# Loading a value table shifted by one row: one copy of 128 rows, or one of 127 rows and one of a single row

## The chip, the cores and the metric

The kernel runs on one core of one Trainium2 chip. The metric is the device time of one execution in microseconds (us). The kernel before was run three times: 3166.93, 3168.73 and 3172.19 us, median 3168.73.

## The reference

The program computes two transformer blocks over 1024 tokens of width 1024, in float32. The part that the change touches is one branch of the second block, a stick-breaking attention with 8 heads of 64 columns. For a query q and the keys before it:

```python
z = einsum('bhqd,bhkd->bhqk', qb, kh) * (dh ** -0.5)
causal = key_pos[None, :] < q_pos[:, None]
log_keep = where(causal, -softplus(z), 0.0)
log_after = cumsum(log_keep, axis=3, reverse=True) - log_keep
w = where(causal, exp(log_sigmoid(z) + log_after), 0.0)
out = einsum('bhqk,bhkd->bhqd', w, vh)
```

The weight of a key is what is left of a stick before that key minus what is left after it. So the sum over keys of weight times value can be written as a sum of "what is left" times the step from one value row to the row before it. The kernel uses that: instead of forming the weights it forms the steps `v[k-1] - v[k]` once for each pair of heads, and the matrix products run with the steps.

## The kernel before, in words

The second block's attention stage (in the code `att2`) takes 64 units in the order of `UNITS`: 32 of branch 0 (a banded softmax attention), then 32 of branch 1 (the stick-breaking attention). A unit is one pair of heads `p` (0 to 3) and one block `t` of 128 queries, for the two heads of the pair. In branch 1 a pair has 8 units, in the order t = 6, 7, 4, 5, 2, 3, 0, 1: units 32 to 39 are pair 0, 40 to 47 pair 1, 48 to 55 pair 2, 56 to 63 pair 3. Two units form a group `g`.

TensorE (PE) makes the scores of a unit (L3459, and a mask product L3468), ScalarE (ACT) turns them into "kept" shares (L3544), VectorE (DVE) makes the running product along the keys (L3647, `left`), TensorE transposes the result (L3480), ScalarE or VectorE copies it out (L3555, L3656), and TensorE multiplies it with the values and the steps (L3500). TensorE works two units ahead with its scores: in one turn of its loop it issues `scores(u + 2)`, the transposes of unit u, and half of the value products of the group before.

Each engine runs its instructions in the order in which they are written. Loads of this stage are issued by GpSimd (POOL) in `pool_att2`, on its own DMA queue, also in written order: every second unit the queries of a group (`load_queries`, L3704, issued once the scores of group g-2 are made, into one of two buffers), and at the units 10, 18, 26, 34, 42 and 50 the keys and values of a pair (`load_pair`, L3251 and L3252). For the pairs of branch 1 the load of the shifted values follows at once (`load_steps`, L3712): row r of the buffer `d` (the names in the trace call it Sc, since it lies in a part of the buffer of that name) has to hold value row r-1, and row 0 has to hold zero. The values lie in memory as `scr_v`, tiled as `[branch, tile t, row in the tile, column]`; in the chip's memory row r of tile t lies on partition r at place t.

The DVE routine `steps(p)` runs at the units 30, 38, 46 and 54: it waits for the shifted values, clears row 0 (L3632), subtracts the values (L3634), and then prepares the values of the last row (L3636). Behind it in VectorE's order stand the running products of the next unit, for which TensorE's transposes wait.

Of the kernel before, what the change touches and what calls it, by code (L numbers as in the profile page):

```python
# [9 lines left out]
ALU = mybir.AluOpType  # L10
# [449 lines left out]
def blk(i, n=128):  # L460
    return slice(i * n, (i + 1) * n)
# [2896 lines left out]
NU = len(UNITS)  # L3358
# [3 lines left out]
def span(br, t):  # L3362
    lo = max(0, t - 4) if br == 0 else 0
    return lo, (t + 1 - lo) * 128

def slot(u, hh):

    return (2 * u + hh) % NS

def score_at(u):

    return 512 * (u % 2) if span(UNITS[u][0], UNITS[u][2])[1] <= 512 else 0
# [30 lines left out]
def turned(k, u, x):  # L3405
    return (k.att2.dve if k.turns_att2[u][x][4] == "dve" else k.att2.act).at("turn", u, x)
# [9 lines left out]
def values_bank(g):  # L3416

    return 6 + g % 2 if g < NG // 2 else 6

def value_sums(g):

    br, p, t = UNITS[2 * g]
    if br:
        left, right = slice(0, 128), slice(128, 256)
        if t == 0:
            return [(0, left, True, True, True), (0, right, False, True, False), (1, right, True, False, True)]
        return ([(kb, slice(0, 256), False, kb == 0, False) for kb in range(t)]
                + [(t, left, True, False, True), (t, right, False, False, False), (t + 1, right, True, False, True)])
    kbs = range(max(0, t - 4), t + 2)  # L3430
    cols = {kb: slice(128 if kb > t else 0, 128 if kb == t - 4 else 256) for kb in kbs}
    order = [t] + [kb for kb in kbs if kb != t]
    return [(kb, cols[kb], True, kb == t, kb == order[-1]) for kb in order]

def v_steps(k, p):

    return k.Sc[:, 5 * (1 - p % 2), :].rearrange("p (t n) -> p t n", t=8)

def pe_att2(k, e, free):
    s, PS = k.att2, k.PS

    def claim(b):
        for x in free[b]:
            e.wait_ge(*x)

    def scores(u):
        br, p, t = UNITS[u]
        lo, n = span(br, t)  # L3450
        pn, g, at = 4 * br + p, u // 2, score_at(u)
        e.wait_ge(*k.in_pair[pn % 2].at(pn, 1))
        e.wait_ge(*k.in_q[g % 2].at(g))
        for a in range(0, n, 512):
            w = min(512, n - a)
            for hh in range(2):
                b, r = 2 * hh + (at + a) // 512, slice(64 * hh, 64 * hh + 64)
                claim(b)
                x = e.matmul(PS[:, b, 0:w], k.q2[r, g % 2, blk(t % 2)], k.k2[r, pn % 2, lo * 128 + a:lo * 128 + a + w],  # L3459
                             start=True, stop=br == 0 or a + w < n)  # L3460
                free[b] = [s.dve.at("max", u, hh) if br == 0 else s.act.at("keep", u, hh)]
                if br == 0 and a + w == n:
                    x.then_inc(*s.pe.mark("s", u, hh))
        if br:
            e.wait_ge(*k.proj2.act.at("mask"))
            c = at + n - 128
            for hh in range(2):
                e.matmul(PS[:, 2 * hh + c // 512, c % 512:c % 512 + 128], k.identr[:, :], k.maskr[:, :], start=False, stop=True).then_inc(*s.pe.mark("s", u, hh))  # L3468

    def turn(u, xs):  # L3470
        br, p, t = UNITS[u]
        for x in xs:
            if x >= len(k.turns_att2[u]):
                continue
            heads, c, w, b, eng = k.turns_att2[u][x]
            claim(b)
            for i, hh in enumerate(heads):
                e.wait_ge(*(s.act.at("exp", u, hh) if br == 0 else s.dve.at("left", u, hh)))
                for q in range(w):
                    y = e.transpose(PS[:, b, blk(w * i + q)], k.E2[:, slot(u, hh), blk(c + q)], k.ident[:, :])  # L3480
            y.then_inc(*s.pe.mark("turn", u, x))
            free[b] = [turned(k, u, x)]

    def values_of(g, half):
        br, p, t = UNITS[2 * g]
        pn, b = 4 * br + p, values_bank(g)
        sums = value_sums(g)
        m = len(sums) // 2
        if half == 0:
            for u in (2 * g, 2 * g + 1):  # L3490
                for x in range(len(k.turns_att2[u])):
                    e.wait_ge(*turned(k, u, x))
            if br:
                e.wait_ge(*s.dve.at("steps", p, 2))
            claim(b)
        for kb, cols, whole, first, last in sums[m:] if half else sums[:m]:
            v = k.v2[:, pn % 2] if whole else v_steps(k, p)
            for hh in range(2):
                r = slice(64 * hh, 64 * hh + 64)
                x = e.matmul(PS[r, b, cols], v[:, kb, r], k.WT2[:, g % 2, hh, kb, cols], start=first, stop=last, skip_group_check=True)  # L3500
        if half == 0:
            return
        free[b] = [s.dve.at("o", g) if br == 0 else s.dve.at("o_lo", g)]
        if br == 0:
            e.wait_ge(*s.dve.at("inv", 2 * g + 1))
            for i in range(2):
                for hh in range(2):
                    c = 2 * hh + i
                    x = e.matmul(PS[64 * hh:64 * hh + 64, b, blk(2 + i)], k.rr[:, g % 2, c:c + 1].to_broadcast([128, 64]), k.ident[:, :],
                                 start=True, stop=True, skip_group_check=True)  # L3510
        x.then_inc(*s.pe.mark("pv", g))

    scores(0)
    scores(1)
    for u in range(NU + 2):
        if u + 2 < NU:
            scores(u + 2)
        if u < NU:
            turn(u, (0, 1))
        if u >= 2:  # L3520
            values_of((u - 2) // 2, u % 2)
        if u < NU:
            turn(u, (2, 3))
    return free
# [74 lines left out]
def dve_att2(k, e):  # L3599
    s, PS, H = k.att2, k.PS, k.H  # L3600
# [26 lines left out]
    def steps(p):  # L3627

        v, d = k.v2[:, p % 2], v_steps(k, p)
        e.wait_ge(*k.in_pair[p % 2].at(4 + p, 1))  # L3630
        e.wait_ge(*k.in_steps[p % 2].at(p))
        e.memset(d[0:1, 0, :], 0.0).then_inc(*s.dve.mark("steps", p, 0))  # L3632
        e.wait_ge(*s.dve.at("steps", p, 0))
        e.tensor_tensor(d, d, v, ALU.subtract).then_inc(*s.dve.mark("steps", p, 1))  # L3634
        e.wait_ge(*s.dve.at("steps", p, 1))
        e.scalar_tensor_tensor(v, v, k.ident[:, 127:128], d, ALU.mult, ALU.add).then_inc(*s.dve.mark("steps", p, 2))  # L3636

    def left(u, hh):
        n, sl = span(1, UNITS[u][2])[1], slot(u, hh)
# [32 lines left out]
    for u in range(NU + 4):  # L3672
        if u < NU and UNITS[u][0] == 0:
            inverse(u)
        if u in (5, 12, 20):
            bias_edges(k, e, (5, 12, 20).index(u) + 1, s.dve)
        if u + 2 < NU and UNITS[u + 2][0] == 0:
            for hh in range(2):
                biased(u + 2, hh)
        if u >= NU // 2 - 2 and u % 8 == 6 and u // 8 - 3 < 4:  # L3680
            steps(u // 8 - 3)
        scan = u + 1 < NU and UNITS[u + 1][0] == 1
        if u >= 4 and u % 2 == 0 and u - 4 < NU and UNITS[u - 4][0] == 1:
            low(u // 2 - 2)
        if scan:
            left(u + 1, 0)
        if u < NU:
            turn(u, (0, 1))
        if scan:
            left(u + 1, 1)  # L3690
        if u < NU:
            turn(u, (2, 3))
        if u >= 4 and u % 2 == 0 and u - 4 < NU and UNITS[u - 4][0] == 0:
            scale(u // 2 - 2)
        if u >= 4 and u % 2 == 1 and UNITS[u - 5][0] == 0:
            low((u - 5) // 2)
# [9 lines left out]

def load_steps(k, e, p):

    rows = k.d_v2.rearrange("b t p n -> (b t p) n")[1023:2047, blk(p)]
    if p == 1:  # L3710
        e.wait_ge(*k.att2.dve.at("max", NU // 2 - 1, 1))
    e.dma_start(v_steps(k, p), rows.rearrange("(t p) n -> p t n", p=128)).then_inc(*k.in_steps[p % 2].mark(p))  # L3712

def pool_att2(k, e):
    for u in range(NU + 2):
        if u % 2 == 0 and u // 2 + 2 < NG:
            load_queries(k, e, u // 2 + 2)
        if u == 2:
            load_pair(k, e, 1)  # L3720
        if u in (2, 4, 6):
            load_bias(k, e, u // 2)
        if u >= 10 and u % 8 == 2 and u // 8 + 1 < 8:
            load_pair(k, e, u // 8 + 1)
            if u // 8 + 1 >= 4:
                load_steps(k, e, u // 8 - 3)
# [517 lines left out]
```

## Time and profile before

| | before |
|---|---|
| median of three runs | 3168.73 us |
| the profiled execution's own time | 3168.73 us |
| its span in the profile | 3166.9 us |
| mean granted TensorE clock | 0.986 |
| TensorE matmuls busy | 97% of the span |
| VectorE busy | 72% |
| ScalarE busy | 40% |
| GpSimd busy | 23% |

The span runs from the first to the last profiled instruction. "Busy" is the share of the span in which an engine had an instruction in work; instructions that issue a DMA show a duration on GpSimd that is the issue's alone, and "to landing" is the time from the issue to the last of its data's arrival. The stage that the change touches lies between 2155 and 2318 us of the span, its second branch from 2173 us on.

### The profile page before, as it was taken

The numbers are of one execution on the slowest core, as the hardware profiler recorded it, in microseconds if no ns is written. First come the engines' busy times: TensorE is split into PE (matmuls) and PEld (weight loads), VectorE is DVE, ScalarE is ACT, GpSimd is POOL, SyncE is SP. The second block draws the span as 40 slices with busy tenths as digits, with TensorE's granted clock in tenths as the row PEclk, the third lists the DMA queues.
The fourth block names the chain that finished last, engine by engine and source line by source line (L and its number), as shares of the span: only waits on it lengthen the run. The fifth ranks groups of instructions, "written<-read, shape, count | busy, mean of one in ns | idle before, by whom it ended". The sixth has DMA issues, their size and how long they took to land.

```text
span 3166.9 us, 37598 instructions
## 1 busy us (share of the span) xinstructions
PE 3066.2 (97%) x14610; PEld 2412.9 (76%) x14610; DVE 2268.3 (72%) x3088; ACT 1274.0 (40%) x2068; POOL 734.5 (23%) x771
## 2 busy tenths in 40 slices
PE   7999998999999899999999999999999989999999
PEld 2577886777887788888877888866677867888787
DVE  6654456985747977778888666666734699999886
ACT  4431114771134433334454333366622444444443
POOL 0202101312111343321001343321123133343101
PEclk9999999999999999999999999999999999999999
DMA  6533362207644222227343335542133422222823
GB/s 217 168 114 141 128 225 104 87 1 252 243 132 150 94 86 81 86 97 281 104 130 121 102 119 171 178 151 63 56 108 115 145 87 82 87 85 73 299 88 112
DMA packets 118874, 408.96 MB, mean 129 GB/s; under 512 B 13768, under 2 KB 16392, under 8 KB 114218
## 3 DMA queue, kind: packets, MB, share of 16 engines
q1 hardware_dynamic: 65626, 200.42, 19.6%
q0 software_dynamic: 53072, 206.14, 18.1%
q8 instruction: 117, 1.92, 0.2%
q14 instruction: 59, 0.48, 0.0%
HBM read 323.60 MB, written 82.90 MB: 128 GB/s over the span
## 4 chain that ended last, share of the span: by engine, by line
PE 84%; DVE 10%; ACT 2%; issue 2%; DMA 2%; SPq 0%; POOL 0%; DVEq 0%; ACTq 0%; POOLq 0%
PE PS L455 23%; PE PS L457 23%; PE PS L456 23%; PE PS L1255 2%; PE PS L3459 2%; PE PS L1295 2%; PE PS L3480 2%; PE PS L3500 2%; DVE HL L411 2%; PE PS L1285 1%; DMA RAW<-in_w_whyp 1%; ACT HL L393 1%; DVE Xp L1110 1%; PE PS L3103 0%; DVE H L750 0%
## 5 line engine op out<-in xcount | busy, mean ns | idle before, releaser
L455 PE MATMUL PS<-H,HL 128*128 128x512 f32 x1920 | 761.3, 397 | 13.7 <-DVE H L3778 7.0
L456 PE MATMUL PS<-H,HL 128*128 128x512 f32 x1920 | 752.5, 392 | 0.0
L457 PE MATMUL PS<-H,HL 128*128 128x512 f32 x1920 | 751.8, 392 | 0.0
L393 ACT ACTIVATE HL<-RAW 128x512 fp32r<-128x512 f32 (+1 forms) x429 | 312.1, 729 | 613.1 <-PE PS L457 560.1
L411 DVE TENSOR_TENSOR HL<-RAW,HL 128x512 fp32r<-128x512 f32 (+1 forms) x429 | 402.9, 940 | 139.6 <-ACT HL L393 131.7
L455 PEld LDWEIGHTS PS<-H,HL 128*128 128x128 f32 x1920 | 363.3, 189 | 102.8 <-issue 18.9
L457 PEld LDWEIGHTS PS<-H,HL 128*128 128x128 f32 x1920 | 363.5, 189 | 76.9
L456 PEld LDWEIGHTS PS<-H,HL 128*128 128x128 f32 x1920 | 363.6, 189 | 76.7 <-issue 2.6
L455 PE MATMUL PS<-HT,HL 128*128 128x512 f32 x720 | 282.8, 393 | 17.7 <-DVE rows L2410 15.5
L457 PE MATMUL PS<-HT,HL 128*128 128x512 f32 x720 | 281.9, 392 | 0.0
L456 PE MATMUL PS<-HT,HL 128*128 128x512 f32 x720 | 281.8, 391 | 0.0
L393 ACT ACTIVATE HL<-SX 128x512 fp32r<-128x512 f32 x180 | 112.9, 629 | 248.7 <-PE PS L457 238.1
L455 PE MATMUL PS<-hsr,HL 128*128 128x512 f32 x464 | 182.1, 392 | 5.9 <-DVE hsr L2524 5.9
L457 PE MATMUL PS<-hsr,HL 128*128 128x512 f32 x464 | 181.5, 391 | 0.0
L456 PE MATMUL PS<-hsr,HL 128*128 128x512 f32 x464 | 181.5, 391 | 0.0
L455 PEld LDWEIGHTS PS<-HT,HL 128*128 128x128 f32 x720 | 136.2, 189 | 49.1 <-DVE HL L411 17.2
L457 PEld LDWEIGHTS PS<-HT,HL 128*128 128x128 f32 x720 | 136.2, 189 | 28.6
L456 PEld LDWEIGHTS PS<-HT,HL 128*128 128x128 f32 x720 | 136.3, 189 | 28.1
L411 DVE TENSOR_TENSOR HL<-SX,HL 128x512 fp32r<-128x512 f32 x180 | 134.0, 747 | 5.2 <-ACT HL L393 2.2
L328 POOL TENSOR_TENSOR SX<-RAW 128x512 f32<-128x512 f32 x56 | 74.0, 1321 | 243.9 <-DVE HL L411 205.1
L335 POOL TENSOR_TENSOR SX<-RAW,SX 128x512 f32<-128x512 f32 x56 | 106.5, 1902 | 93.6 <-DVE HL L411 93.6
L455 PEld LDWEIGHTS PS<-hsr,HL 128*128 128x128 f32 x464 | 87.6, 189 | 24.8 <-issue 6.9
(467 smaller groups left out, 5468.5 us busy)
## 6 DMA issues: line engine op xcount, KB each, us to landing
RAW<-in_w_up SPq DMA_DIRECT2D x100, 512.0 KB, 3.6
RAW<-in_w_down SPq DMA_DIRECT2D x82, 512.0 KB, 3.8
RAW<-in_w_proj SPq DMA_DIRECT2D x48, 512.0 KB, 3.6
scr_hid<-hidr POOLq DMA_DIRECT2D x36, 512.0 KB, 2.9
RAW<-in_w_wmodr SPq DMA_DIRECT2D x32, 512.0 KB, 4.3
HL<-in_w_dfwd POOLq DMA_DIRECT2D x16, 1024.0 KB, 7.0
HL<-in_w_dinv POOLq DMA_DIRECT2D x16, 1024.0 KB, 5.4
RAW<-in_w_wout SPq DMA_DIRECT2D x26, 512.0 KB, 4.4
```

The lines of the kernel that those rows point to most:

```text
L328: e.tensor_tensor(SX[:, 0, :], b[:, 0:512], b[:, 512:1024], ALU.add).then_inc(*signal.mark(j, "s1"))
L335: e.tensor_tensor(SX[:, 2, :], a[:, 512:1024], SX[:, 1, :], ALU.subtract).then_inc(*signal.mark(j, "s4"))
L393: e.activation(part_slot(k, p)[0], src, ACT.Copy).then_inc(*k.high.mark(j, x))
L411: e.tensor_tensor(lo, part_source(k, j, x)[0], hi.bitcast(F32), ALU.subtract).then_inc(*k.low.mark(j, x))
L455: e.matmul(out, lh, rh, start=first, stop=False, skip_group_check=goes_on)
L456: e.matmul(out, lh, rl, start=False, stop=False, skip_group_check=goes_on)
L457: return e.matmul(out, ll, rh, start=False, stop=last, skip_group_check=goes_on)
L1255: x = e.matmul(k.PS[:, 3 * m + c, 0:b - a], k.q1[r, h % 2, blk(t)], k.k1[r, h % 2, a:b], start=True, stop=True)
L1295: x = e.matmul(PS[:, 7, 0:128], k.WT1[:, j % 2, kb, :], k.v1[:, j // 8 % 2, kb, :], start=(kb == 0), stop=(kb == 9))
L3459: x = e.matmul(PS[:, b, 0:w], k.q2[r, g % 2, blk(t % 2)], k.k2[r, pn % 2, lo * 128 + a:lo * 128 + a + w], start=True, stop=br == 0 or a + ...
L3480: y = e.transpose(PS[:, b, blk(w * i + q)], k.E2[:, slot(u, hh), blk(c + q)], k.ident[:, :])
L3500: x = e.matmul(PS[r, b, cols], v[:, kb, r], k.WT2[:, g % 2, hh, kb, cols], start=first, stop=last, skip_group_check=True)
```

## The change

The shifted values were loaded with one copy that starts one row early (row 1023 of both branches laid end to end, so that the first row is the last one of the other branch, and is cleared afterwards by VectorE). Now GpSimd clears row 0 first (L3712 after), then copies rows 0 to 126 of each tile to the partitions 1 to 127 (L3713), and row 127 of the tiles 0 to 6 to partition 0 at the places 1 to 7 (L3714). VectorE's clearing instruction is gone, and its subtraction waits for both copies and for GpSimd's clearing.

```diff
@@ pe_att2, values_of
             if br:
-                e.wait_ge(*s.dve.at("steps", p, 2))
+                e.wait_ge(*s.dve.at("steps", p, 1))
@@ dve_att2, steps
         e.wait_ge(*k.in_pair[p % 2].at(4 + p, 1))
-        e.wait_ge(*k.in_steps[p % 2].at(p))
-        e.memset(d[0:1, 0, :], 0.0).then_inc(*s.dve.mark("steps", p, 0))
+        e.wait_ge(*k.in_steps[p % 2].at(p, 1))
+        e.wait_ge(*s.pool.at("first", p))
+        e.tensor_tensor(d, d, v, ALU.subtract).then_inc(*s.dve.mark("steps", p, 0))
         e.wait_ge(*s.dve.at("steps", p, 0))
-        e.tensor_tensor(d, d, v, ALU.subtract).then_inc(*s.dve.mark("steps", p, 1))
-        e.wait_ge(*s.dve.at("steps", p, 1))
-        e.scalar_tensor_tensor(v, v, k.ident[:, 127:128], d, ALU.mult, ALU.add).then_inc(*s.dve.mark("steps", p, 2))
+        e.scalar_tensor_tensor(v, v, k.ident[:, 127:128], d, ALU.mult, ALU.add).then_inc(*s.dve.mark("steps", p, 1))
@@ load_steps
-    rows = k.d_v2.rearrange("b t p n -> (b t p) n")[1023:2047, blk(p)]
+    s, d, src = k.att2, v_steps(k, p), k.d_v2[1][:, :, blk(p)].rearrange("t p n -> p t n")
     if p == 1:
-        e.wait_ge(*k.att2.dve.at("max", NU // 2 - 1, 1))
-    e.dma_start(v_steps(k, p), rows.rearrange("(t p) n -> p t n", p=128)).then_inc(*k.in_steps[p % 2].mark(p))
+        e.wait_ge(*s.dve.at("max", NU // 2 - 1, 1))
+    at = k.in_steps[p % 2]
+    e.memset(d[0:1, 0, :], 0.0).then_inc(*s.pool.mark("first", p))
+    e.dma_start(d[1:128], src[0:127]).then_inc(*at.mark(p, 0))
+    e.dma_start(d[0:1, 1:8], src[127:128, 0:7]).then_inc(*at.mark(p, 1))
```

On GpSimd, at pair 2 of the second branch (scr_v holds the values, scr_qk the queries and keys), before:

```order
L3251 DMA k_118<-scr_qk 128x1024 [waits att2_sums]
L3252 DMA v_119<-scr_v 128x8x128
L3712 DMA Sc_120<-scr_v 128x8x128
L3704 DMA q_117<-scr_qk 128x256 [waits att2_sums] x4
L3251 DMA k_118<-scr_qk 128x1024 [waits att2_sums]
```

and after:

```order
L3251 DMA k_118<-scr_qk 128x1024 [waits att2_sums]
L3252 DMA v_119<-scr_v 128x8x128
L3712 MEMSET Sc_120 1x128
L3713 DMA Sc_120<-scr_v 127x8x128
L3714 DMA Sc_120<-scr_v 1x7x128
L3703 DMA q_117<-scr_qk 128x256 [waits att2_sums] x4
L3251 DMA k_118<-scr_qk 128x1024 [waits att2_sums]
```

One issue has become a clearing and two issues; the four query loads behind it keep their place.

On VectorE, at the same pair, before:

```order
L3647 SCALAR_TENSOR_TENSOR E_121<-E_121,PS 128x128 [waits att2_act_out] x2
L3632 MEMSET Sc_120 1x128 [waits in_steps0,in_pair0]
L3634 TENSOR_TENSOR Sc_120<-Sc_120,v_119 128x1024 [waits att2_dve_out]
L3636 SCALAR_TENSOR_TENSOR v_119<-v_119,ident,Sc_120 128x1024 [waits att2_dve_out]
L3667 TENSOR_TENSOR H<-PS,H 128x256 [waits att2_act_out]
L3647 SCALAR_TENSOR_TENSOR E_121<-E_121,PS 128x256 x2
```

and after:

```order
L3646 SCALAR_TENSOR_TENSOR E_121<-E_121,PS 128x128 [waits att2_act_out] x2
L3633 TENSOR_TENSOR Sc_120<-Sc_120,v_119 128x1024 [waits att2_pool_out,in_steps0,in_pair0]
L3635 SCALAR_TENSOR_TENSOR v_119<-v_119,ident,Sc_120 128x1024 [waits att2_dve_out]
L3666 TENSOR_TENSOR H<-PS,H 128x256 [waits att2_act_out]
L3646 SCALAR_TENSOR_TENSOR E_121<-E_121,PS 128x256 x2
```

The clearing is gone from the row of VectorE, and the wait for the loads has moved to the subtraction. The same stands at all four pairs. Nothing moves on TensorE, ScalarE or SyncE.

## Rows read from the trace of the kernel before

**Rows 1.** Windows: busy us of PE, PEld, DVE, ACT, POOL; clock; DMA share; GB/s.
```profile
2200.00:2230.00 30.00, 29.60 (x214) 18.34 (x212) 21.98 (x23) 18.28 (x38) 3.97 (x6) 1.00 0.23 67
2230.00:2265.00 35.00, 34.91 (x258) 22.18 (x255) 27.07 (x26) 21.81 (x44) 5.03 (x8) 1.00 0.19 61
2265.00:2300.00 35.00, 34.91 (x252) 22.26 (x253) 25.28 (x26) 22.87 (x47) 4.50 (x7) 1.00 0.20 65
```

**Rows 2.** Timeline: VectorE around the steps of pair 2: start, us, form, [idle before].
```profile
2246.90 0.17 DVE L3632 MEMSET Sc<- 1x128 f32 x1
2247.10 1.23 DVE L3634 TENSOR_TENSOR Sc<-Sc,v 128x1024 f32<-128x1024 f32 x1
2248.36 1.28 DVE L3636 SCALAR_TENSOR_TENSOR v<-v,ident,Sc 128x1024 f32<-128x1024 f32 x1
...
2251.74 3.93 DVE L3647 TENSOR_TENSOR_SCAN E<-E,PS 128x896 f32<-128x896 f32 x2 [0.59 <-ACT E L3544]
2257.85 0.43 DVE L3667 TENSOR_TENSOR H<-PS,H 128x256 fp32r<-128x256 f32 x1 [2.19 <-ACT H L3571]
```

**Rows 3.** Timeline: GpSimd's issues at pair 2.
```profile
2233.56 0.90 POOL L3252 DMA_DIRECT2D v<-scr_v  x1
2234.45 0.89 POOL L3712 DMA_DIRECT2D Sc<-scr_v  x1
2239.87 0.56 POOL L3704 DMA_DIRECT2D q<-scr_qk  x1 [4.53 <-PE PS L3468]
```

**Rows 4.** The lines L3712 and L3632 over the whole span.
```profile
L3712 POOL DMA_DIRECT2D Sc<-scr_v x4: 889/889/892, 2161.9 to 2266.7; - x4
...
DMA to landing us min/median/max: 6.3/6.4/6.9
...
L3632 DVE MEMSET Sc<- x4: 165/165/165, 2175.1 to 2279.2; 1x128 f32 x4
```

**Rows 5.** The line L3252 (values), its issues one by one.
```profile
L3252 POOL DMA_DIRECT2D v<-scr_v x1: 899/899/899, 2161.0 to 2161.0; - x1
...
DMA to landing us min/median/max: 6.3/6.3/6.3
...
L3252 POOL DMA_DIRECT2D v<-scr_v x1: 902/902/902, 2201.6 to 2201.6; - x1
...
L3252 POOL DMA_DIRECT2D v<-scr_v x1: 899/899/899, 2265.9 to 2265.9; - x1
...
DMA to landing us min/median/max: 5.7/5.7/5.7
```

**Rows 6.** DMA view, 2247.5 to 2251.0: a query load alone.
```profile
q0 software_dynamic: 48, 0.13, 10.0%
...
q<-scr_qk POOLq DMA_DIRECT2D x1, 128.0 KB, 2.5
```

**Rows 7.** DMA view, 2232.5 to 2241.5: keys, values, shifted values and one query load.
```profile
q0 software_dynamic: 500, 1.77, 61.5%
...
v<-scr_v POOLq DMA_DIRECT2D x1, 512.0 KB, 5.8
```

**Rows 8.** Line L3704, window 2163 to 2166: the query load issued at 2164.7.
```profile
DMA to landing us min/median/max: 4.4/4.4/4.4
```

**Rows 9.** Timeline: the first scores of each pair on TensorE.
```profile
2173.75 1.77 PE L3459 MATMUL PS<-k,q 64*128 64x512 f32 x8
...
2216.46 1.77 PE L3459 MATMUL PS<-k,q 64*128 64x512 f32 x8
...
2248.72 1.77 PE L3459 MATMUL PS<-k,q 64*128 64x512 f32 x8
...
2280.97 1.77 PE L3459 MATMUL PS<-k,q 64*128 64x512 f32 x8
```

**Rows 10.** TensorE after its one long wait: the timeline row, and a window.
```profile
2182.59 2.90 PE L3459 MATMUL PS<-k,q 64*128 64x512 f32 x6 [2.97 <-ACT E L3544]
...
2182.60:2190.30 7.70, 7.70 (x32) 4.61 (x34) 4.91 (x6) 3.02 (x5) 0.54 (x1) 0.56 0.05 17
```

## The prediction

> **What bounds the kernel now.** I read the windows of the stage first, then the timelines of VectorE, GpSimd and TensorE around the four places, then the DMA view. In the windows the reader is to see that TensorE is busy for 29.60 of 30 us, and then twice for 34.91 of 35 us, in the three windows behind 2200 us [rows 1]. So in that stage TensorE sets the time, and whatever makes it wait is paid in full. VectorE has room there: it is busy for 27.07 of 35 us, and its timeline shows it idle for 0.59 and 2.19 us right behind the steps of pair 2 [rows 2]. Pair 0 is different: TensorE waits once for 2.97 us for ScalarE, and runs behind that for 7.70 us at a mean granted clock of 0.56, most of it at the lower of its two levels, 1.2 GHz instead of 2.4 [rows 10]. That is 7.70 x (1 - 0.56) = 3.4 us lost.
>
> **What is removed.** Four clearings on VectorE, 165 ns each [rows 4], 0.7 us in all, and the wait between them and the subtraction. Behind them stand two idle stretches of 2.8 us together [rows 2], so I take this at nothing; if that cover were gone it would be worth 0.7 us. TensorE's wait for the steps counts one less and otherwise stays.
>
> **What is added on GpSimd.** A clearing of one row and an issue of 7 pieces, four times. No row shows either. The nearest are the 165 ns of the same clearing on VectorE and 0.56 to 0.90 us for an issue [rows 2 to 4], so about 0.7 to 1.1 us for each pair. GpSimd idles for 4.53 us behind this place [rows 3], so this alone is free; uncovered it would be at most 4.4 us, and nothing excludes that an issue of 7 pieces is cheaper.
>
> **The copy of 127 rows.** This is the term that decides. The old copy has 128 rows of 8 pieces of 512 bytes, and 16 DMA engines work on it: 8 rows each. The query load alone is 48 packets, 32 with data (4 KB each) and 16 that end it, one for each engine, which are equal shares [rows 6]. 127 rows have no equal shares: 127 is prime. Either the engines get unequal shares (15 times 8 rows and once 7), or the copy isn't divided and one engine moves all 127. No copy from GpSimd in this kernel has such a count, so I price both ends.
>
> - Divided: the same landing, 6.4 us after the issue [rows 4]. It is used 2246.90 - 2234.45 = 12.4 us after the issue [rows 2, 3], so the copy costs nothing.
> - Undivided: the DMA view gives the engine time of a known amount. A query load alone takes 10.0% of 16 engines over 3.5 us = 5.6 us for 128 KB [rows 6], so 512 KB are 22.4 engine-us, 22.2 for 127/128 of it. With several copies at once it is 61.5% x 16 x 9.0 = 88.6 us for 1.77 MB, or 26.2 us for 0.524 MB [rows 7]. One engine alone has nobody beside it, so I take 22.2 and keep 26.2 for the range. The rest of a landing is 2.5 - 5.6/16 = 2.2 us [rows 6].
>
> The ends, 0 and some 20 us for each pair, are far apart. I take the undivided one: all shares that the rows show are equal ones, and a divider that deals equal shares finds only 1 for 127.
>
> The Trainium skill, "DMA: Bandwidth & Descriptors", section "Why a DMA increments its semaphore by 16 and not by 1", says that the descriptor generator uses the largest number of engines up to 16 that divides the slowest dimension of both sides, one engine for 127 partitions; by that rule the sum is the one below. The same paragraph names an exception: GpSimd's generator gives some direct copies all 16 engines with rounded-up shares, 127 partitions included. By the exception the copy would be free, and the kernel stays where it is; it is the third case below. The trace shows equal shares only and decides nothing between them.
>
> **Who waits for it.** Two things stand behind the copy. VectorE's subtraction waits for it, and behind that the running products of the next unit. And the query loads stand behind it: GpSimd issues them in order, and each has a share on the engine that carries the long copy. The rows show that a query load does queue: issued at 2164.7, 2.8 us behind the shifted values of pair 0 [rows 4], it lands after 4.4 us, not 2.5 [rows 6, 8]. The first query load behind the copy (issued at 2239.87 for pair 2 [rows 3]) holds the queries for the first scores of the new pair, at 2173.75, 2216.46, 2248.72 and 2280.97 us [rows 9]. That is the earlier wait on TensorE, so it sets the loss.
>
> How late is that load? Before, 8 + 8 + 2 rows of keys' or values' packets were outstanding on an engine at most; now 127 rows, 1016 pieces, lie on one. I expect that GpSimd can't hold that many beside others: it waits for the values' copy to land before it issues the long one, and for the long one before it issues the queries. The values land at 2161.0 + 6.3 = 2167.3, 2201.6 + 5.7 = 2207.3, 2233.6 + 5.8 = 2239.4 and 2265.9 + 5.7 = 2271.6 [rows 5, 7]. The long copy lands 2.2 + 22.2 = 24.4 us later, the queries 2.5 us after that: 2194.2, 2234.2, 2266.3, 2298.5. Against the scores' starts that is 20.5, 17.7, 17.6 and 17.5 us, 73.3 us in all. VectorE is not later: it has the long copy at 2263.8, subtracts and prepares for 2.5 us, and is done at 2266.3, when TensorE resumes.
>
> **The clock.** Each wait of this length should be followed by a stretch below full clock as before, 3.4 us [rows 10]. Pair 0 pays that already, so three more: 10 us.
>
> **The sum.** 73.3 + 10.2 = 83.5 us on the profiled execution, which took 3168.73 us (a span of 3166.9 and 1.8 around it), and is also the median: 3252 us.
>
> **The rivals.**
>
> 1. *Undivided, but GpSimd isn't held.* The long copy starts as before: it lands at the old 6.4 us, less its own 1.4 us (22.4/16), plus 22.2, so 27.2 us after its issue, and the query share right behind it, 0.4 us later. For pair 2: 2234.45 + 27.6 = 2262.1 against 2248.72, 13.3 us. The other pairs give 13.6 and 13.3, pair 0 16.2, together 56 us, with the clock 67: 3235 us. For it: no issue on GpSimd was ever long. Against it: no engine had to hold 1016 pieces.
> 2. *Undivided, queries not in the way.* If only VectorE's wait counted, its start at 2246.90 would be 14.7 us late, less 2.8 us of idle time and some 1 us of lead: 11 us for each of three pairs, some 5 at pair 0, with the clock 3216 us. Against it stands the queueing of [rows 8].
> 3. *The copy is divided all the same.* Then nothing on TensorE's path changes: 3168 to 3169 us, not slower. For it: nothing forces equal shares. The most that it could gain is the 0.7 us.
> 4. *One engine is slower than its share.* If its pieces of 512 bytes can't follow one another as quickly as they do over 16 engines, say at half the rate, each pair costs 22 us more: 3340 us. Against it: values and shifted values have the same pieces of 512 bytes and the window with them costs 26.2 us for 512 KB, near the 22.4 of a load with pieces of 1 KB [rows 6, 7].
>
> **The numbers.** Chances: the forecast 0.52, rival 1 0.20, rival 2 0.06, rival 3 0.15, rival 4 0.07. With packets at 26.2 us the forecast becomes 3268; with a longer slow clock behind each wait (as much again) 3280. The likeliest case's own range is 3235 to 3280. The range that holds 8 in 10 runs from 3210 (rival 2) to 3290, and leaves out rival 3 and most of rival 4. A measurement of this kernel tells about 0.2% (6 us) from no change: faster 0.02, same 0.13, slower 0.85.
>
> **What would show it.** On GpSimd's row of the changed kernel, the second copy's issue or the query load behind it stands long, or is started some 25 us late. The landing of the 127 rows is 24 to 32 us after its issue, where 6.4 stood. The share of the DMA engines is about 1/16 for 22 us after each of the four places. TensorE's longest waits are four of 13 to 20 us in front of the scores of the units 32, 40, 48 and 56, and each is followed by a granted clock near 0.5. If the landing stays near 6.4 us the forecast is wrong at its first step; if it is long and TensorE waits in front of transposes, for VectorE, rival 2 holds.

## The result

| | before | after |
|---|---|---|
| median | 3168.09 us (3166.93 to 3172.19) | 3283.03 us (3279.61 to 3284.72) |
| span of the profiled execution | 3166.9 us | 3283.4 us |
| mean granted TensorE clock | 0.986 | 0.969 |
| DMA packets | 118874 | 126618 |

The changed kernel is slower by 115 us: the ratio is 1.0359, with a 95% interval from 1.0341 to 1.0377. The forecast was 3252 us, in a range from 3210 to 3290. The time lies in the range, 31 us above the forecast, so the loss itself was 38% larger than forecast (115 for 83.5). The section on the steps says which terms were too small, and which was too large.

First the page of the changed kernel: busy time by engine, then the DMA's total, then the group of the scores (line 3459) with its idle time.

```profile
PE 3072.4 (94%) x14610; PEld 2417.2 (74%) x14610; DVE 2268.7 (69%) x3084; ACT 1273.8 (39%) x2068; POOL 760.8 (23%) x779
...
DMA packets 126618, 409.20 MB, mean 125 GB/s; under 512 B 21488, under 2 KB 24140, under 8 KB 121962
...
L3459 PE MATMUL PS<-k,q 64*128 64x128 f32 (+3 forms) x384 | 91.3, 538 | 114.0 <-DMA q<-scr_qk 79.6
```

No engine got much more to do. What is new is 114.0 us of idle time ahead of the scores, most of it put down to the query load. The timeline of TensorE shows where it lies (start, duration, form, [idle before it, and what ended it]). These are the four places of [rows 9]:

```profile
2203.15 3.36 PE L3459 MATMUL PS<-k,q 64*128 64x512 f32 x8 [29.61 <-issue]
...
2272.73 3.18 PE L3459 MATMUL PS<-k,q 64*128 64x512 f32 x8 [25.95 <-DMA q<-scr_qk]
2333.66 3.36 PE L3459 MATMUL PS<-k,q 64*128 64x512 f32 x8 [27.20 <-DMA q<-scr_qk]
2394.03 3.36 PE L3459 MATMUL PS<-k,q 64*128 64x512 f32 x8 [26.44 <-DMA q<-scr_qk]
```

Four waits, 109.2 us in all. "Issue" at the first one stands for a wait whose end the trace doesn't name; the queries were issued 2.7 us ahead of it, as at the other three, so it is the same wait.

Now GpSimd at pair 2, beside [rows 3]: before, values, shifted values and queries were issued at 2233.56, 2234.45 and 2239.87.

```profile
2291.22 0.90 POOL L3252 DMA_DIRECT2D v<-scr_v  x1
2292.12 0.19 POOL L3712 MEMSET Sc<- 1x128 f32 x1
2297.22 6.70 POOL L3713 DMA_DIRECT2D Sc<-scr_v  x1 [4.91 <-issue]
2303.92 0.53 POOL L3714 DMA_DIRECT2D Sc<-scr_v  x1
2330.95 1.12 POOL L3703 DMA_DIRECT2D q<-scr_qk  x2 [26.51 <-issue]
```

Read it from the top. The values are issued. GpSimd then stands still for 4.91 us, and starts the copy of 127 rows 6.0 us after the values' issue. The values landed 5.6 us after it here (5.7 us in [rows 5]). Issuing the copy takes 6.70 us, where the old one took 0.89. Then GpSimd stands still for another 26.51 us before it issues two query loads at once, both long overdue.

When have the 127 rows landed? The lines of the two copies, first the 127 rows, then the 7 pieces:

```profile
L3713 POOL DMA_DIRECT2D Sc<-scr_v x4: 6698/6706/6711, 2167.2 to 2357.7; - x4
...
DMA to landing us min/median/max: 21.6/21.7/21.7
...
L3714 POOL DMA_DIRECT2D Sc<-scr_v x4: 526/530/546, 2173.9 to 2364.4; - x4
...
DMA to landing us min/median/max: 26.0/26.4/26.7
```

The 21.7 us must not be taken for the landing of the 127 rows. Both copies count on one semaphore, 16 counts each, and the view gives the first copy the first 16 of these 32. At pair 2 those have come by 2318.9, while the long copy's packets go on until 2329.9. The last count comes 26.7 us after the second issue (2303.92), at 2330.6: the 127 rows have landed 33.4 us after their issue began. So where several copies count on one semaphore, the landing of the last is to be read as it stands, and for the copies ahead of it the figure is only a lower bound. That holds for the experiments below too.

The waits of the stage, all engines together, give the totals over the four pairs (us in all, times, longest):

```profile
POOL q L3703 <- issue: 104.7, 4, 26.5
DVE Sc L3633 <- issue: 101.5, 4, 26.1
PE PS L3459 <- DMA q<-scr_qk: 79.6, 3, 27.2
...
PE PS L3459 <- issue: 29.6, 1, 29.6
...
POOL Sc L3713 <- issue: 19.2, 4, 5.4
```

The DMA view of the first wait, 2175 to 2199 us:

```profile
DMA packets 2018, 0.57 MB, mean 24 GB/s; under 512 B 1888, under 2 KB 1894, under 8 KB 2018
...
q0 software_dynamic: 2018, 0.57, 13.5%
```

Only GpSimd's queue moves anything, at 24 GB/s; with four copies of the old kind at once it was 1.77 MB in 9 us [rows 7]. The data of the long copy goes in 127 packets of 4096 bytes, one after the other, most of them 0.19 us long. None starts before its issue has ended; at pair 2 the first starts at 2304.79 and the last ends at 2329.93, which is 25.1 us (24.6 to 25.1 over the four pairs). The other 1888 packets are a surprise: nearly all carry 32 bytes. They are told of at the end.

**The sum of the loss.** The starts of the scores in [rows 9] and in the rows above split it. Pair 0's scores start at 2203.15 and not at 2173.75: 29.40 us. The other three waits are 25.95, 27.20 and 26.44. From one pair's scores to the beginning of the next wait the changed kernel takes 43.63, 33.73 and 33.93 us, where it was 42.71, 32.26 and 32.25: 0.92, 1.47 and 1.68 more. From the last scores to the end it takes 3.4 more. That is 109.0 + 7.5 = 116.5 us, the difference of the spans.

### The profile page after: what moved, and what is told of

Read it like the earlier page. It is cut to its first block, busy times and chain, and to the rows that moved or that the text cites. A ratio compares the mean times of both kernels' runs of the same rounds, so it can differ in the third digit from the quotient of the medians.

```text
span 3283.4 us, 37603 instructions
## 1 busy us (share of the span) xinstructions
PE 3072.4 (94%) x14610; PEld 2417.2 (74%) x14610; DVE 2268.7 (69%) x3084; ACT 1273.8 (39%) x2068; POOL 760.8 (23%) x779
## 2 busy tenths in 40 slices
DMA packets 126618, 409.20 MB, mean 125 GB/s; under 512 B 21488, under 2 KB 24140, under 8 KB 121962
## 4 chain that ended last, share of the span: by engine, by line
PE 81%; DVE 10%; issue 5%; ACT 2%; DMA 2%; SPq 0%; POOL 0%; DVEq 0%; ACTq 0%; POOLq 0%
PE PS L455 22%; PE PS L457 22%; PE PS L456 22%; PE PS L3459 2%; PE PS L1255 2%; PE PS L1295 2%; PE PS L3480 2%; PE PS L3500 2%; DVE HL L411 2%; PE PS L1285 1%; DMA RAW<-in_w_whyp 1%; ACT HL L393 1%; DVE Xp L1110 1%; DVE H L750 0%; PE PS L3103 0%
## 5 line engine op out<-in xcount | busy, mean ns | idle before, releaser
L455 PEld LDWEIGHTS PS<-H,HL 128*128 128x128 f32 x1920 | 363.8, 189 | 103.8 <-issue 19.2
L3459 PE MATMUL PS<-k,q 64*128 64x128 f32 (+3 forms) x384 | 91.3, 538 | 114.0 <-DMA q<-scr_qk 79.6
L3459 PEld LDWEIGHTS PS<-k,q 64*128 64x128 f32 x384 | 39.6, 200 | 149.1 <-issue 137.0
```

Of the source, the lines that this page charges most:

```text
L455: e.matmul(out, lh, rh, start=first, stop=False, skip_group_check=goes_on)
```

## The experiments

All times below are against the kernel before, measured beside it on the same chip (medians of 3168.81, 3167.3 and 3169.43 us in the three groups). In all but one, the edit starts from the changed kernel. The edits shown leave out the marks on semaphores (`.then_inc(...)`) and the waits that count them; `...` stands for other lines left out.

**1. The rows in counts that divide.** 112 rows (16 x 7) and 15 rows.

```
-    e.dma_start(d[1:128], src[0:127])
+    e.dma_start(d[1:113], src[0:112])
+    e.dma_start(d[113:128], src[112:127])
```

> The changed kernel, with the copy of 127 rows cut into one of 112 rows and one of 15; clearing, the copy of 7 pieces and the wait stay. Theory (the 127 rows go undivided over one DMA engine, and all of the loss follows from that): 112 rows have 16 equal shares and 15 rows have 15, so both land some 5 to 8 us after their issue, no issue on GpSimd is long (0.9 us, not 6.7), and the time is that of the kernel before, 3166 to 3171 us. Rival (the loss is in what was added around the copy: GpSimd's clearing ahead of it, a second copy to wait for, GpSimd's order): with three copies instead of two the time stays at 3283 us or goes above.

Measured: 3169.95 us, a ratio of 1.0005 (0.9996 to 1.0015). The line of the 112 rows (duration in ns, then the landing, as the lower bound that it is):

```profile
L3713 POOL DMA_DIRECT2D Sc<-scr_v x4: 841/848/849, 2163.0 to 2267.8; - x4
...
DMA to landing us min/median/max: 6.0/6.0/6.4
```

The same bytes to the same places, with one issue more, and the loss is gone. So the clearing on GpSimd, the third issue and the shorter work on VectorE cost and gain nothing that can be measured. All of the 115 us comes from the form of one copy.

**2. The same 127 rows, one piece each.** Eight copies of 127 rows x 1 piece in place of one of 127 x 8.

```
-    e.dma_start(d[1:128], src[0:127])
+    for t in range(8):
+        e.dma_start(d[1:128, t], src[0:127, t])
```

> The changed kernel, with the copy of 127 rows made as eight copies of 127 rows by one piece of 512 bytes, so that each side of a copy counts rows and nothing else. The exception that the Trainium skill names in DMA: Bandwidth & Descriptors (some direct copies of GpSimd get all 16 engines with unequal shares, 127 partitions included): each lands 2.5 to 3 us after its issue, eight issues take 8 x 0.55 = 4.4 us, and the time is 3167 to 3172 us. Without an exception: each copy is 127 pieces on one engine, 3 to 4 us of its time, several engines side by side; each lands after 5 us or more, with 32-byte packets beside it as in the changed kernel's trace, and the time is still within 3168 to 3180. The landings and the packet count tell them apart, not the time. Rival (127 rows are slow in any form): near 3283 us.

Measured: 3168.66 us, a ratio of 1.0001 (0.9991 to 1.001). The line of the eight copies, 32 in all, then that of the 7 pieces behind them, whose landing is that of the last of the nine copies on their semaphore:

```profile
L3714 POOL DMA_DIRECT2D Sc<-scr_v x32: 528/531/560, 2161.1 to 2269.8; - x32
...
L3715 POOL DMA_DIRECT2D Sc<-scr_v x4: 502/506/513, 2165.3 to 2270.3; - x4
...
DMA to landing us min/median/max: 2.9/3.3/3.8
```

127 is as prime as before, and yet these copies are divided. The packets in the trace say so: each of the 32 copies has 15 packets of 4096 bytes (8 rows) and one of 3588 (7 rows, and the 4 bytes that end a share), and there is no packet of 32 bytes, the mark of an undivided copy. The prime number is not the whole cause, then: a count of 127 with nothing beside it is dealt out in unequal shares, and 127 x 8 is not. The Trainium skill, "DMA: Bandwidth & Descriptors", section "Why a DMA increments its semaphore by 16 and not by 1", states both the divisor rule and an exception for some direct copies of GpSimd. The runs agree with both: the 127 x 8 copy is under the rule (25 us on one engine), the 127 x 1 copy is under the exception (15 shares of 8 rows and one of 7).

**3. 126 rows and 1.** 126 is no multiple of 16, but 14 divides it.

```
-    e.dma_start(d[1:128], src[0:127])
+    e.dma_start(d[1:127], src[0:126])
+    e.dma_start(d[127:128], src[126:127])
```

> The copy is issued as 126 rows and 1 row. 126 is no multiple of 16, but 14 divides it. If the rows go to the largest number of engines up to 16 that divides their count, 14 engines take 9 rows each: 9 x 0.19 = 1.7 us of one engine, an issue of about 1 us, a landing of 6 to 8 us, no wait, and the time of the kernel before, 3165 to 3172 us. If the copy is only divided where 16 (or a power of two) divides the rows, 126 lie on one engine or on two: 63 x 0.19 = 12 us on two, with a landing of some 15 us and 3170 to 3200 us, or 23.7 us on one and 3265 to 3285 us.

Measured: 3167.95 us, a ratio of 0.9996 (0.9986 to 1.0006). The line of the 126 rows:

```profile
L3713 POOL DMA_DIRECT2D Sc<-scr_v x4: 1006/1006/1014, 2160.5 to 2265.5; - x4
...
DMA to landing us min/median/max: 6.1/6.2/6.5
```

One row fewer turns an issue of 6.70 us into 1.01 us. It isn't the number of pieces that makes the issue long (1008 here, 1016 there), it is that they go undivided. This is the cleanest pair of the study, and it agrees with the largest divisor up to 16, here 14.

**4. A smaller undivided part.** 96 rows and 31 rows, and 31 is prime.

```
-    e.dma_start(d[1:128], src[0:127])
+    e.dma_start(d[1:97], src[0:96])
+    e.dma_start(d[97:128], src[96:127])
```

> The copy is issued as 96 rows (a multiple of 16) and 31 rows (a prime, 248 pieces of 512 B). If the cost grows with the rows that lie on one engine, these 31 rows take 31 x 0.19 = 5.9 us there, land some 8 to 11 us after their issue, and are in time for VectorE, which uses them 12.4 us after it: 3168 to 3176 us. The issue of the 31 rows then lies between 1 and 3.5 us on GpSimd (a line through 4.6 us for 508 pieces and 6.7 us for 1016 gives 3.5 for 248). If the cost comes with every count that 16 engines can't share, by a fixed hold of GpSimd and not by size, the queries are still held for more than 10 us: 3210 us or more.

Measured: 3166.97 us, a ratio of 1.0 (0.9991 to 1.0009). The line of the 31 rows, that of the 7 pieces behind them with the landing of the last, and VectorE's subtraction at pair 3:

```profile
L3714 POOL DMA_DIRECT2D Sc<-scr_v x4: 2039/2045/2058, 2160.3 to 2266.0; - x4
...
L3715 POOL DMA_DIRECT2D Sc<-scr_v x4: 526/526/542, 2162.3 to 2268.1; - x4
...
DMA to landing us min/median/max: 9.6/10.1/10.4
...
2278.39 1.23 DVE L3633 TENSOR_TENSOR Sc<-Sc,v 128x1024 f32<-128x1024 f32 x1 [0.81 <-issue]
```

The cost goes with the size of the undivided part, and this one is only just in time. By the counts in the trace the 31 rows have landed 11.5 to 12.2 us after their issue began, somewhat later than the 8 to 11 us expected, and VectorE starts within 0.1 us of the last count at all four pairs, with up to 0.81 us of waiting. The issue of the 31 rows takes 2.04 us for 248 pieces, twice what 126 rows take: the mark of an undivided copy is there, and costs nothing that can be measured (TensorE has one new wait of 1.8 us in this stage, and its wait for ScalarE is 0.7 us shorter).

**5. Two undivided halves.** Two copies of 127 rows x 4 pieces.

```
-    e.dma_start(d[1:128], src[0:127])
+    for i in range(2):
+        e.dma_start(d[1:128, 4 * i:4 * i + 4], src[0:127, 4 * i:4 * i + 4])
```

> The changed kernel, with the copy of 127 rows by 8 pieces cut into two of 127 rows by 4 pieces. Theory (one engine for a copy, GpSimd held while an engine has no room for some 1024 pieces): each copy has 508 pieces on one engine, its issue takes half of 6.7 us, 3.4; it needs not wait for the values' copy, so GpSimd's idle time of 4.3 to 5.4 us in front of it goes; each needs 12 us of its engine. If the two get different engines they run side by side, the queries come some 5 to 8 us late instead of 26, and the time is 3190 to 3210 us. If both get the same engine the queries are as late as in the changed kernel less the first hold, 3255 to 3275 us. Rival (the hold is there for any copy on one engine, whatever its size): the idle time of 25 us in front of the query load stays, near 3283 us.

Measured: 3234.95 us, a ratio of 1.0208 (1.0191 to 1.0225): outside what was expected. The line of the halves, that of the 7 pieces with the landing of the last, then the waits in the stage:

```profile
L3714 POOL DMA_DIRECT2D Sc<-scr_v x8: 4561/4577/4599, 2159.5 to 2319.3; - x8
...
L3715 POOL DMA_DIRECT2D Sc<-scr_v x4: 537/538/552, 2168.7 to 2323.8; - x4
...
DMA to landing us min/median/max: 15.9/16.3/16.4
```

```profile
POOL q L3703 <- issue: 64.1, 4, 16.2
...
PE PS L3459 <- DMA q<-scr_qk: 43.7, 3, 14.8
```

Each half takes 4.6 us to issue, so the two take 9.2 us where the whole takes 6.7. But the values' landing no longer holds GpSimd (1.4 us idle ahead of the halves in all four pairs, for 19.2), and the queries are held for 16 us and not 26. TensorE waits 60.8 us (43.7, and 17.1 at pair 0) for 109.2.

What was expected too short is the time of the two engines. The trace doesn't name a packet's engine, but one engine alone makes 5 to 6 packets of 4096 bytes in a us. At pair 0 there are 5 to 6 a us from 2165 to 2172, 11 from 2172 to 2177, and 5 to 6 again until 2184. So the halves do lie on two engines, but these run side by side for 5 us only. The second half's data starts at 2172 and not when its issue ends (2168.7). By then the small packets of the first half, which go to the engines without its data, are just through: the last one of each engine carries 16 bytes, and these go from 2171.3 to 2172.7. The same order stands at the other three pairs. So the loss is neither a fixed toll for each undivided copy, nor just the engine's time for its own rows: the second copy also waited, it seems, for its engine's small packets of the first.

**6. The queries from another queue.** SyncE issues the query loads of the second branch, on semaphores of their own; the copy of 127 rows stays with GpSimd.

```
+    for g in range(16, NG):
+        load_queries(k, e, g)
...
-        if u % 2 == 0 and u // 2 + 2 < NG:
+        if u % 2 == 0 and u // 2 + 2 < 16:
```

> The changed kernel, but the query loads of the second branch are issued by SyncE on its own queue and no longer stand behind the long copy on GpSimd. Theory (TensorE's 25 to 30 us are the query load, issued only after the long copy has landed; VectorE's wait alone would end about 4 us of cover earlier, and its 2.5 us of work are beside the query load): TensorE no longer waits for a DMA in front of the scores but in front of transposes, for VectorE; each pair loses about 21 us instead of 27, pair 0 less; 3235 to 3262 us. Rival A (VectorE's wait is the whole loss and the queries add nothing): within 3 us of 3283. Rival B (the queries are the whole loss, VectorE has room for the copy): 3168 to 3185 us.

Measured: 3261.7 us, a ratio of 1.0293 (1.0278 to 1.0309). The waits of TensorE in the stage:

```profile
PE PS L3503 <- DVE H L3669: 76.8, 6, 25.1
PE PS L3483 <- DVE WT L3658: 18.7, 1, 18.7
```

The scores don't wait any more. TensorE now waits for VectorE, which waits for the copy itself (104.4 us in four waits, nearly the 101.5 of before this edit). Two consumers stand behind the long copy, at nearly the same distance, and taking one away gives back only 21 us of 115. GpSimd's hold and its long issue are still in this kernel.

**7. The long copy from another queue.** SyncE issues the copy of 127 rows and the one of 7 pieces; GpSimd keeps the clearing and the queries.

```
+    for p in range(4):
+        e.wait_ge(*k.att2.pe.at("pv", 4 * (p + 2) + 3))
+        if p == 1:
+            e.wait_ge(*k.att2.dve.at("max", NU // 2 - 1, 1))
+        copy_steps(k, e, p)
```

> SyncE issues the copy of 127 rows and the 7-piece copy; GpSimd keeps the clearing. My theory is that the loss has two parts: one DMA engine moves all 127 rows (some 24 us from 2.2 us after the issue), whoever issues it, and GpSimd's own part (its issue of 6.7 us, 4.3 to 5.4 us held ahead of it and 26 us held behind it), which belongs to GpSimd as the issuer. So here GpSimd's part goes: the queries are issued on time, the 127 rows land 24 to 28 us after their issue, and VectorE's subtraction still waits 10 to 17 us for them. That is near the case where VectorE's wait alone counts: 3200 to 3230 us, with the DMA share near 6% during the waits. If the division belongs to GpSimd's generator alone, and a copy that SyncE issues is spread over the engines, VectorE waits for nothing and the time is that of before, 3168 to 3172 us. If the engine serves the queries' share only behind the 127 rows, whichever queue they come from, TensorE waits before the scores as before, 3240 us or more.

Measured: 3225.4 us, a ratio of 1.0188 (1.0173 to 1.0204). SyncE's own issues at pair 1 (the copy, then the 7 pieces), then the waits of the stage, then SyncE's queue in the DMA view from 2168 to 2178:

```profile
2200.96 0.26 SPq L3715 DMA_DIRECT2D Sc<-scr_v  x1
2201.27 26.62 SPq L3716 DMA_DIRECT2D Sc<-scr_v  x1
```

```profile
DVE Sc L3639 <- issue: 65.0, 4, 16.9
PE PS L3506 <- DVE H L3672: 47.5, 6, 15.6
```

```profile
q1 hardware_dynamic: 411, 0.21, 6.9%
```

Three things show. The copy is undivided here too: 411 pieces of 512 bytes in 10 us, 6.9% of 16 engines, 24.3 ns apiece, which would make 24.7 us of the 1016. So the undivided form doesn't belong to GpSimd. Its issue is 0.26 us, but the next issue of the same engine is held for 26.6 us. And GpSimd's queries aren't held at all any more. VectorE's subtraction still starts at 2231.23 us at pair 1, 30.3 us after the copy's issue and not 24 to 28, so this part was expected too short: at pair 1 the pieces go from 2201.87 to 2230.53, 28.7 us. They are slow in the first 10 us, while GpSimd's loads run too (260 pieces from 2202 to 2212, for 425 at the pace of the time from 2222 to 2228). The time lies inside what was expected, and near the case "queries not in the way" of the prediction (3216).

The query load that GpSimd issues at 2164.5 us, while the long copy runs until 2183.2, lands after 5.2 us (the same load took 4.4 in the kernel before [rows 8], and a lone one 2.5 [rows 6]):

```profile
L3709 POOL DMA_DIRECT2D q<-scr_qk x1: 537/537/537, 2164.5 to 2164.5; - x1
...
DMA to landing us min/median/max: 5.2/5.2/5.2
```

The Trainium skill, "DMA: Bandwidth & Descriptors", section "SWDGE vs HWDGE vs iDMA", says that the two kinds of queue feed different queues within each DMA engine, and that the engine takes turns between them. The 5.2 us agree with taking turns: behind the whole long copy its share would have landed some 19 us after the issue.

**8. A better order at the one old wait.** The kernel before has one long wait on TensorE in this stage, 2.97 us for ScalarE with a slow clock behind it [rows 10]. There ScalarE prepares two units at once, and changes its function table three times within 6.3 us (three loads of 1.28 us). This edit starts from the kernel before.

```
         if soon:
             exponents(u + 1, 0)
-        if later:
+        if later and not soon:
             exponents(u + 2, 0)
         if u < NU:
             turn(u, (0, 1))
         if soon:
             exponents(u + 1, 1)
+        if later and soon:
+            exponents(u + 2, 0)
```

> The kernel before, with one thing changed: where two units are prepared at once (behind unit 30), ScalarE makes both exponents of unit 31 ahead of the first of unit 32, so that it switches its function table fewer times and gives TensorE its buffer earlier. The copy of the shifted values is the old one. If TensorE's wait of 2.97 us at that place and the slow clock behind it are due to this order, most of 2.97 + 3.4 us comes back: 3162 to 3166 us, with no wait of more than 0.5 us for ScalarE there. If another wait takes its place (for the later exponent of unit 32), or the clock falls there all the same, the time is within 1 us of the kernel before.

Measured: 3164.1 us, a ratio of 0.9989 (0.998 to 0.9998). The window from 2175 to 2192 us, first of the kernel before, then of this one (busy us of PE, PEld, DVE, ACT, POOL; clock; DMA share; GB/s), and TensorE's row:

```profile
2175.00:2192.00 17.00, 13.93 (x72) 7.82 (x70) 8.61 (x14) 11.22 (x17) 0.54 (x1) 0.80 0.02 9
```

```profile
2175.00:2192.00 17.00, 15.31 (x112) 9.53 (x112) 13.61 (x14) 12.36 (x22) 1.08 (x2) 1.00 0.03 9
```

```profile
2178.45 2.79 PE L3459 MATMUL PS<-k,q 64*128 64x512 f32 x8 [1.69 <-ACT E L3544]
```

ScalarE loads its table once there and not three times. The wait shrinks from 2.97 to 1.69 us, not below 0.5 as expected, and the clock stays full. The span falls from 3166.9 to 3162.2 us, 4.7 us: 1.3 of the wait, and 17 x (1.00 - 0.80) = 3.4 of the clock. The medians differ by 3.2 us, and the executions of one kernel by more than that, so the split is that of these two profiles.

**9. Both.** The changed kernel with 112 and 15 rows, and ScalarE's order of experiment 8.

> The changed kernel with 112 and 15 rows in place of 127, and with the order of ScalarE of the last one. If the two are independent, it takes what that one takes, to within 1.5 us (the 112 and 15 rows cost 0.8 us in the earlier run, inside its interval): 3162 to 3167 us. If the freed 0.7 us on VectorE is worth anything once TensorE's wait at that place is gone, it is below that one by up to 0.7 us. If the added issues on GpSimd now meet something that the wait had covered, it is 2 us or more above.

Measured: 3163.62 us, a ratio of 0.9988 (0.9979 to 0.9997). It is no different from experiment 8. The same window of its profile:

```profile
2175.00:2192.00 17.00, 15.31 (x99) 9.35 (x96) 11.87 (x12) 10.89 (x20) 0.85 (x2) 0.90 0.02 9
```

Its wait for ScalarE is 1.69 us too, but here the clock falls behind it, for half of what the kernel before lost (17 x 0.10 = 1.7 us). So the full clock of experiment 8's profile isn't sure to come with the order. The idea of the change, rid of its one bad copy, is worth nothing that can be measured even with ScalarE's wait shortened. This and experiment 8 are the fastest kernels here, both faster than the kernel before by about 0.1%; their intervals end at 0.9997 and 0.9998, so it is barely shown.

## The prediction's steps against the runs

**TensorE sets the stage's time; VectorE's freed 0.7 us is worth nothing; GpSimd's clearing is free.** Right. Experiments 1 and 9 have all three and stand at 1.0005 and at the time of experiment 8.

**The copy of 127 rows is undivided.** Right for this copy. But the reason given, that a divider with equal shares finds only 1 for 127, holds only for 127 rows x 8 pieces: 127 x 1 is divided (experiment 2). The row evidence (equal shares everywhere) could not have told the two apart; the change happens to have the form that the reason fits.

**One engine needs 22.2 us.** Too small by 2.4 to 2.9 us. From the first of the 127 packets to the end of the last it is 24.6 to 25.1 us. It lies between the two ends of 22.2 and 26.2, nearer to the one kept for the range than to the one that was taken because nobody is beside it. This is a smaller part of the miss. Rival 4 (half the rate, 44 us a copy) falls with the same number, and rival 3 (divided all the same) with the copy before it.

**The landing is 2.2 + 22.2 = 24.4 us after the start of the issue.** This is the step that failed, and the largest term of the miss. Its 2.2 us hold the short issue of a query load (0.56 us), as all issues in the rows are short. The undivided copy's issue takes 6.70 us, and its first packet starts only 0.9 us behind the issue's end. At pair 2, counted from the values' issue:

| | forecast | measured |
|---|---|---|
| GpSimd free to issue the copy | 5.8 us | 6.0 us |
| copy's issue, to VectorE's start on it | 24.4 us | 33.5 us (6.7 + 26.8) |
| from there to the scores' start | 2.5 us | 3.0 us |
| scores | 32.7 us | 42.4 us |

The start on VectorE is this row, against 2263.8 in the prediction:

```profile
2330.70 1.22 DVE L3633 TENSOR_TENSOR Sc<-Sc,v 128x1024 f32<-128x1024 f32 x1 [26.09 <-issue]
```

The difference is 9.7 us: 6.7 of it the issue, 2.4 the longer transfer with its start, 0.6 the rest. The waits on TensorE follow: 109.0 us for 73.3, 35.7 more, of which four issues of 6.7 are 27. That the time still lies in the range is partly luck: the upper end of 3290 was made up of slower packets and a longer slow clock, and what fills it is the long issue, which the sum didn't have.

**GpSimd is held for the values' landing, and holds the queries until the long copy has landed.** Right in both halves: 4.3 to 5.4 us ahead of the copy, 25.8 to 26.5 behind it. No row of before showed such a hold; it was inferred from the amount outstanding. Experiments 4 and 5 agree with that as its cause: with 508 pieces the hold ahead goes, and with 248 both go. But a count of an engine's own pieces alone doesn't explain experiment 5, where each of two engines has 508 and the queries are still held until both halves have landed (last count at 2184.61, queries issued at 2184.96 at pair 0). That it is a lack of room for descriptors, and how much room there is, no run here shows. Rival 1 (not held, 3235) falls with this.

**The queries and not VectorE set the loss.** Right as to which wait ends last (experiment 6 gives back 21 us), but the distance between the two was misjudged. The prediction let rival 2 cost 11 us a pair. With the queries out of the way by themselves VectorE's wait costs nearly 25 (experiment 6: 3261.7). Only with the long issue and the hold gone as well is it about the 15 us of experiment 7 (3225.4, for 3216).

**The clock.** The forecast was 3.4 us for each of three pairs, 10.2. The windows (columns as in [rows 1]) show a low clock through the wait and a short way beyond it:

```profile
2310.00:2333.00 23.00, 0.00 (x0) 0.00 (x0) 2.27 (x2) 0.00 (x0) 1.12 (x2) 0.50 0.13 27
...
2333.66:2336.60 2.94, 2.94 (x8) 1.24 (x8) 1.08 (x2) 0.00 (x0) 0.00 (x0) 0.50 0.00 0
2336.60:2339.60 3.00, 3.00 (x18) 1.47 (x18) 1.32 (x1) 2.00 (x3) 0.00 (x0) 0.93 0.00 0
```

At pair 2 that is 2.94 x 0.50 + 3.00 x 0.07 = 1.7 us, where 3.4 was taken from [rows 10]. At the pairs 0 to 3 it is 2.1, 1.4, 1.7 and 2.2 us, 7.4 in all, which is most of what the sum of the loss has beside the waits (7.5 us, of which the shorter wait for ScalarE takes 0.9 off). The term was too large by 2.8 us: a wait nine times as long costs less clock behind it. And that pair 0 pays nothing new because it pays already was wrong. Its old wait for ScalarE is still there (2.06 us ahead of 2212.88) and so is its slow stretch, and the 2.1 us of the new wait come on top:

```profile
2214.20:2220.90 6.70, 6.70 (x32) 4.11 (x30) 4.31 (x3) 2.53 (x3) 0.54 (x1) 0.50 0.06 20
```

Behind the short wait of the kernel before the clock is full through the wait and low only behind it, as its windows show; here much of the low stretch had passed during the wait, where it costs nothing.

```profile
2179.65:2182.59 2.94, 0.01 (x1) 0.01 (x1) 0.00 (x0) 2.91 (x5) 0.00 (x0) 1.00 0.00 0
2182.59:2185.50 2.91, 2.91 (x7) 0.90 (x7) 2.38 (x4) 0.49 (x2) 0.00 (x0) 0.66 0.00 0
2185.50:2188.50 3.00, 3.00 (x14) 2.46 (x16) 0.73 (x3) 2.51 (x3) 0.54 (x1) 0.50 0.12 44
```

**The marks to look for.** The long issue or the late query load on GpSimd: both are there. The landing after 24 to 32 us: 33.4 at pair 2, just outside. The waits: four, at the four places, but of 26 to 30 us and not 13 to 20. DMA share of about 1/16 for 22 us: it was 13.5%, twice that, because of the packets of 32 bytes (28 us of engine time in that window, beside 24 of the packets with data). The clock near 0.5 behind each wait: there, for 2.9 to 4.4 us.

## What to carry to other kernels

Ask of each copy which counts it has, not only how many bytes: one row less (126 x 8 pieces for 127 x 8) is the difference between 14 engines and one, here between 0 and 115 us. Where a shift by one row makes a count awkward, split the copy into 112 and 15 rows, or any parts that divide well, or keep the awkward part small (31 rows cost nothing that can be measured, though they were only just in time). And price an undivided copy in three places: the engine's time, the issue on the engine that writes it, and everything that this engine issues behind it.

## What the runs showed that had not been expected

**Packets of 32 bytes on idle engines.** The changed kernel has 7744 packets more than the kernel before, and 0.24 MB more: 31 bytes each. Counted in the trace at one pair there are 15 x 127 = 1905 of 32 bytes for the 127 rows, 15 x 31 = 465 in experiment 4, 2 x 9 = 18 in experiment 3 (two idle engines, nine packets on each busy one), and 1 with the 15 rows of experiment 1. So each of these copies of GpSimd gives every engine that it leaves out one small packet for each packet of a busy one. Experiment 7, issued by SyncE, has none. The profile shows each as 15 ns long, but the 127 of an idle engine take from 2304.6 to 2319.9 at pair 2 of the changed kernel, 0.12 us each. There nobody waits for them, as the long copy takes longer, and experiment 4 has no more loss for its 465. In experiment 5 the second half seems to wait for them.

**The length of the issue.** On GpSimd it was 0.85 us for 112 x 8 pieces, 1.01 for 126 x 8, and for undivided ones 2.04 (31 x 8), 4.57 (127 x 4) and 6.70 (127 x 8). It goes with the small packets and not with the pieces, but not in a straight line. Whether writing them is what takes the time wasn't separated.

**One form of the same count is divided.** Copies of 127 x 1 pieces go out in 16 shares (experiment 2), copies of 127 x 4 and 127 x 8 in one, all from GpSimd. What besides the second dimension decides it stays open.
